# Another order of the mixers in a woven two-layer trunk

**Trace summary.** The page is one execution under the profiler, slowest core; times in us unless marked ns, Lnnn a source line. Parts: engine busy times, 40 slices in busy tenths (PEclk is TensorE's granted clock), DMA queues, the critical chain, the costliest instruction groups (busy, mean ns, idle before and its releaser), DMA issues.

```text
span 2437.8 us, 36054 instructions; the slowest of 8 cores (2403.5 to 2437.8 us)
## 1 busy us (share of the span) xinstructions
PE 1971.0 (81%) x11278; PEld 1041.8 (43%) x11278; DVE 1228.4 (50%) x2643; ACT 1105.8 (45%) x2248; POOL 532.8 (22%) x829
## 2 busy tenths in 40 slices
PE   3666588797777788897888898888888897889985
PEld 1334445564444445465544343343334443434432
DVE  7554377533355453774345453764445534544461
ACT  2231354724434422556256653354456626564351
POOL 4613013111221211231113221231122311222110
PEclk8765788998889889999999999899989999899998
DMA  6354756865446378667676658667863774554785
GB/s 139 67 124 106 166 106 123 156 116 100 87 105 139 69 164 173 123 123 154 112 160 113 96 95 162 127 134 144 168 103 66 121 126 84 100 105 80 131 141 126
DMA packets 166632, 294.56 MB, mean 121 GB/s; under 512 B 35616, under 2 KB 106400, under 8 KB 165152
## 3 DMA queue, kind: packets, MB, share of 16 engines
q0 software_dynamic: 58176, 211.84, 51.8%
q1 hardware_dynamic: 108272, 80.42, 11.4%
HBM read 471.72 MB, written 31.72 MB: 207 GB/s over the span
## 4 chain that ended last, share of the span: by engine, by line
PE 50%; DMA 13%; DVE 13%; ACT 11%; issue 9%; POOL 2%; SPq 1%; DVEq 0%; ACTq 0%; POOLq 0%
PE ps L408 10%; PE ps L426 7%; PE ps L386 7%; PE ps L2287 6%; PE ps L626 5%; DMA arena<-wd 3%; DMA arena<-wc 2%; DMA arena<-wgu 2%; PE ps L1585 2%; DVE arena L341 2%; PE ps L2278 2%; DMA xT<-hg 2%; ACT arena L466 1%; PE ps L2519 1%; PE ps L2520 1%
## 5 line engine op out<-in xcount | busy, mean ns | idle before, releaser
L386 PE MATMUL ps<-arena 128*128 128x512 bf16 (+1 forms) x1760 | 375.6, 365 | 30.9 <-DMA arena<-wgu 17.5
L426 PE MATMUL ps<-arena 128*128 128x512 bf16 (+1 forms) x1760 | 373.5, 364 | 29.8 <-DVE arena L493 29.2
L408 PE MATMUL ps<-arena 128*128 128x512 bf16 (+1 forms) x1760 | 334.2, 346 | 16.2 <-DMA arena<-wd 15.8
L2287 PE MATMUL ps<-arena 128*128 128x512 bf16 (+1 forms) x960 | 218.0, 377 | 81.1 <-DMA arena<-wc 31.6
L386 PEld LDWEIGHTS ps<-arena 128*128 128x128 bf16 x1760 | 177.7, 104 | 190.4 <-issue 64.8
L426 PEld LDWEIGHTS ps<-arena 128*128 128x128 bf16 x1760 | 175.6, 103 | 186.6 <-issue 63.6
L408 PEld LDWEIGHTS ps<-arena 128*128 128x128 bf16 x1760 | 173.9, 99 | 167.0 <-issue 24.7
L516 DVE SCALAR_TENSOR_TENSOR arena<-arena,consts_sb 128x512 f32<-128x512 f32 x176 | 137.6, 782 | 186.8 <-ACT arena L466 186.1
L253 POOL DMA_DIRECT2D arena<-wgu x176 | 95.7, 544 | 518.2 <-PE ps L426 447.7
L456 ACT COPY arena<-ps 128x512 f32<-128x512 f32 (+1 forms) x220 | 109.4, 497 | 184.4 <-PE ps L386 183.9
L466 ACT ACTIVATE arena<-ps,consts_sb 128x512 f32<-128x512 f32 (+1 forms) x220 | 158.2, 719 | 63.0 <-DVE arena L493 62.7
(11 more groups left out here) (271 smaller groups left out, 2935.4 us busy)
## 6 DMA issues: line engine op xcount, KB each, us to landing
arena<-wgu POOLq DMA_DIRECT2D x176, 512.0 KB, 6.7
arena<-wd POOLq DMA_DIRECT2D x88, 512.0 KB, 7.0
arena<-wc POOLq DMA_DIRECT2D x64, 512.0 KB, 6.5
arena<-wab POOLq DMA_DIRECT2D x40, 512.0 KB, 7.5
arena<-wo POOLq DMA_DIRECT2D x32, 512.0 KB, 7.5
xT<-xp SPq DMA_DIRECT2D x6, 2048.0 KB, 14.7
xT<-hg SPq DMA_DIRECT2D x32, 256.0 KB, 6.6
hg_s<-xT SPq DMA_DIRECT2D x32, 256.0 KB, 5.9
```

The costliest lines, as they stand in the source:

```text
L386: ins = nc.tensor.matmul(K.ps[u % 2][:, 0:wd], lhsT=w[:, 0, k, :], rhs=L.hT[:, k, c0:c0 + wd], start=k == 0, stop=k == KT - 1)
L408: ins = nc.tensor.matmul(K.ps[b][:, 0:wd], lhsT=w, rhs=L.actT[:, f, c0:c0 + wd], start=f == 0, stop=f == FT - 1)
L426: ins = K.nc.tensor.matmul(K.ps[2 + u % 2][:, 0:wd], lhsT=w[:, 1, k, :], rhs=L.hT[:, k, c0:c0 + wd], start=k == 0, stop=k == KT - 1)
L2287: ins = K.nc.tensor.matmul(K.ps[bank][:, 0:wd], lhsT=w[:, i % 2, k, :], rhs=L.hT[:, k, c0:c0 + wd], start=k == 0, stop=k == KT - 1)
```

**Old kernel.**

| what | before |
|---|---|
| median time (3 runs) | 2446.42 us (2439.68 to 2449.84) |
| the profiled execution: its time | 2439.93 us |
| its span on the slowest core | 2437.8 us |
| TensorE busy | 1971.0 us (81%) |
| VectorE (DVE) busy | 1228.4 us (50%) |
| ScalarE (ACT) busy | 1105.8 us (45%) |
| chain that ended last | PE 50%, DMA 13%, DVE 13%, ACT 11%, issue 9% |
| xT<-xp on the SyncE queue, 2048 KB | 14.7 us median to landing |
| mean granted TensorE clock, slowest core | 0.891 |

**Reference program.**

```python
for layer in range(DEPTH):                 # DEPTH = 2
    h = _rmsnorm(x, norm_mix[layer])
    y, state = _ab_mixer(h, pos, ...) if layer % 2 == 0 else _hgrn_mixer(h, ...)
    x = x + y
    h = _rmsnorm(x, norm_ffn[layer])
    y, buf = _conv_ffn(h, conv[layer], ...)   # (silu(conv(h @ w_gate)) * (h @ w_up)) @ w_down, D_FF = 2816
    x = x + y
return _rmsnorm(x, norm_final), states...
```

**Modification.** C of segment 1 now stands ahead of A of segment 2. The final norm of segment 0 stays in slot 4, which now holds A2; that of segment 1 moves from slot 6 to slot 5, which holds A3. A's scratch for its norm is laid out 576 wide for every segment. The slots from the fourth on are now: C1 with the MLP of C0 (two spans); final norm 0, A2 with the MLP of C1; final norm 1, A3 with the MLP of A2; C2 with the MLP of A3; C3 with the MLP of C2.

```diff
-MIX = [("A", 0), ("A", 1), ("C", 0), ("A", 2), ("C", 1), ("A", 3), ("C", 2), ("C", 3)]
+MIX = [("A", 0), ("A", 1), ("C", 0), ("C", 1), ("A", 2), ("A", 3), ("C", 2), ("C", 3)]
...
-    L.sq = at(u0, [KT, W], BF16)
-    L.rs = at(u0 + KT * W // 2, [W])
+    L.sq = at(u0, [KT, W0], BF16)
+    L.rs = at(u0 + KT * W0 // 2, [W0])
...
-FINAL = {4: 0, 6: 1, 8: 2}
+FINAL = {4: 0, 5: 1, 8: 2}
```

**Effect.** Change in run time: +2.2%.

The kernel takes 2499.49 us (median of 4 runs) against 2443.05 us for the kernel before on the same chip: a ratio of 1.0221, interval 1.0187 to 1.0255. By that ratio it is slower by some 54 us, and it lies outside the forecast range. The medians in us of this document take in executions in a second, slower state of the chip, with a lower clock on some cores (one of the four here took 2613.03 us), while ratios, profiles and slot lengths are of fast executions alone. The profiled execution took 2502.72 us; the span of its slowest core, core 2, is 2500.8 us.

A forecast was written before the change was run, and what follows sets the result against it. The prediction took slots to be bound mostly by TensorE, with gaps where DVE or ScalarE chains run late. It summed -3 + 9 + 1 - 3 = +4, so 2450 us, 8 times in 10 between 2426 and 2474.

The forecast's parts named there:

- If costs simply added up, the sum would not move.: Whole row of slots: the same mixers, MLPs and final norms are only dealt out anew, so their total time stays.
- 4 us for each norm, plus 1 for the wider one.: A slots that take the final norms, where DVE is busier: 4 us each, 1 for the wider, 9 us more.
- So the wait costs 0 to 3 us.: A2's slot: the rotary angles' position table, queued on SyncE behind the store and next input load, costs 0 to 3 us.
- Beside a C mixer I take 22: saved 3.: Two-span MLP moved from an A to a C mixer's slot: 22 us instead of 25, saving 3.
- Giving back about 3 because C slots lose their norm.: C slots without their final norm: about 3 us taken off the sum.
- further 1: The 1 us added in the sum after the 9 us for the norms, without a name of its own there.
- The strongest way to the other side: C recurrence gaps hide the wider MLP, only some 8 of 25 us paid, norms hide in A slots: 2429 us.

**Why the prediction was wrong.**

The forecast was 2450 us, with 8 chances in 10 between 2426 and 2474. The kernel takes 2499.49 us, a ratio of 1.0221.

**The main cause.** Two final norms now stand ahead of an A mixer, in slots 4 and 5. The A slots grew from 239.0 us to 266.6 and 258.9 (medians over the cores of one profiled execution), 47.5 us together of the 54.4 that the slots lost. With the norm of segment 1 alone moved back beside a C mixer, its A slot fell from 258.9 to 242.1 us. About half of the 47.5 came through the SyncE queue: A's position and S5 tables are issued only after the final norm and its store, and the write of u, with which A sends its S5 input through DRAM and back, lands behind them. It took 19 and 29 us on the slowest core, where before it took 6.6, and TensorE stood 16 and 15 us for the result (12.1 and 12.0 in the mean of the cores). With the tables issued first the two slots fell to 252.6 and 247.5 us: 25.4 us back, of which 7.0 were lost again in slot 3, and the kernel's ratio fell to 1.0149. The other half is the norm itself, its work and its six steps at the head of the weave. By the slots it is mostly the steps: with the tables first, the stores late and the norms' work left out, but the steps kept, the slots stayed at 254.3 and 250.2 us; with the steps gone too they fell to 243.1 and 238.4, and with the stores gone as well to 240.0 and 237.4. The kernel's ratios, 1.0183 with the work, 1.0122 without it and 1.0082 without the steps, have intervals that overlap from one to the next and do not settle how much is work and how much is steps. With norms and stores all out, 1.0077 is left, 0.35 of the loss, 12.5 us of it in slots 3 to 6 of the profile.

**"If costs simply added up, the sum would not move."** That was the base of the sum, and it does not hold. What an A slot costs depends on when its mixer gets going. With the norm's steps A's first S5 product starts 58.3 us into slot 5 instead of 47.3, and the slot ends at 249.0 instead of 239.4. In slot 4 the same product starts 53.8 us in instead of 47.4, and the slot ends at 254.0 instead of 243.6, so more is lost there than the late start. A C slot did not behave so: its first projection came 6 us later with a norm (26.1 us after the slot's start, against 20.2 in the C slot without one), and the slot was shorter, 266.8 us against 269.6.

**"4 us for each norm, plus 1 for the wider one."** This term failed by size and by mechanism. It priced the norm's own DVE and ScalarE work. Leaving that work out took 2.7 and 0.5 us off the two slots, less than they scatter. What the term left out is the place in the order: in the change a norm cost 27.6 and 19.9 us, and with the queue's late tables out of the way still 13.6 and 8.5 us.

**"So the wait costs 0 to 3 us."** The prediction followed the queue to the first table, the positions, and stopped there. So far it was near: the angles started 39 us into the slot, forecast was 42 to 43, and DVE waited 6.5 us for the positions on the slowest core. The eight S5 tables and the write of u behind them were in the same queue, and those cost TensorE 16 us more in slot 4 and, with the store of segment 1's output ahead, 15 us in slot 5, where the prediction had put no wait at all.

**"Beside a C mixer I take 22: saved 3."** The two-span MLP costs 23.3 us beside A (262.3 against 239.0) and 22.8 beside C (294.5 against 271.7). The size was near; the saving is 0.5 us, less than slots scatter.

**"Giving back about 3 because C slots lose their norm."** The sign was wrong, and the prediction's own lines had pointed the other way: 269 us with a norm, 274 without. The sum is also loosely written: its further 1 has no name and can only be the wait. The C slots without a norm had 271.7 us, and those with one 269.2 and 266.8: 7.4 us lost. It is small but repeats: the slot of C2 had 266.1 to 266.8 us in the three kernels with a norm there and 270.8 to 275.7 in the eight without. Moving segment 1's norm back beside C2 gave both sides back, 258.9 to 242.1 us in the A slot and 271.7 to 266.5 in the C slot, and the kernel fell to a ratio of 1.0117.

**The strongest way to the other side**, gaps of the C recurrence that the wider MLP fills, is not seen: the wide MLP pays 22.8 us there, and not some 8.

The sum as measured: 47.5 for the norms in A slots, 7.4 for the C slots that lost them, and 0.5 saved on the wide MLP make 54.4 us. Part of the 47.5 is clock: TensorE's mean granted clock in slots 4 and 5 is 0.89 and 0.90 over the cores, against 0.93 in the A slot before, and its busy time there rose from 202.6 to 214.4 and 211.2 us. The window of 60 to 80 us into slot 4, where TensorE stood longest, has 0.70 against 0.82 in the A slot before. The norms' own matmuls are 3.8 and 3.3 us of that rise (TensorE's busy time at the norms' line in these slots, less that in the A slot before). The other 7.8 and 5.1 us are in the rest of the matmuls, under the lower granted clock.

What stays open: how the norm's half divides between work and steps, why slot 4 loses more than its late start, why a C slot is shorter with a norm ahead of its mixer, and whether issuing the stores and the input load later really made slots 4 to 6 longer (257.0, 250.7 and 275.7 us, against 252.6, 247.5 and 270.8), since A2 with unchanged instructions had 252.6 us in one kernel and 256.2 in another. Issuing the tables first also lengthened slot 3 from 294.5 to 301.5 us, and TensorE's waits for the down projection's weights there rose from 2.5 to 5.9 us.

**What to carry to other kernels.**

When work moves to another stage, follow its queue to the end: what is issued behind it, which of that is a round trip, and who stands still for it. Price work that is put ahead of a stage's chain by the delay of that chain's first steps as well as by its own busy time. Leaving out its work and then its place in the order can tell the two apart, given enough executions of each. Issue loads whose buffers are free ahead of anything that waits, but look at what they then collide with.

**What the runs showed that was not expected.**

- An issue on SyncE can itself take long: three table loads behind the 2 MB load of the input took 5.1, 8.0 and 3.8 us of the sequencer, where the input load itself took 0.6.
- A 256 KB write issued behind a 2 MB transfer and eight table loads took 19 and 29 us to land on the slowest core; the same write took 6.6 us where the last table had been issued 34 us before it.
- Work ahead of a stage can make it shorter: the C slots with a final norm had 269.2 and 266.8 us, those without 269.6 to 271.7.
- With the norm's arithmetic gone and its steps kept, two slots moved by 3 us; with the steps gone they moved by 23, in one profiled execution of each kernel. The ratios, 1.0183, 1.0122 and 1.0082, do not show that split.
